# A hybrid encoder layer on one NeuronCore: the attention and state-space loop rewritten around float32r scores, column-tiled values and decay rows brought by DMA

## The chip, the core and the metric

The kernel runs on one NeuronCore of a Trainium2 chip. The metric is the device time in microseconds (us) of one execution. Three runs of the kernel before gave 1171.43, 1172.59 and 1172.86 us, a median of 1172.59 us. All arrays are float32 in HBM.

## What is computed

One encoder layer over two sequences of width 1024: a prompt of 256 tokens (2 tiles of 128) and a sample of 512 tokens (4 tiles). The part that the change touches, cut from the reference:

```python
sc = einsum("bqkgd,bskd->bkgqs", q * hd**-0.5, k)      # 8 query heads, 2 key heads, hd 64
pr = softmax(sc, axis=-1)
o  = einsum("bkgqs,bskd->bqkgd", pr, v)

a_cum = cumsum(a)                                       # per head, forward and backward
decay_in = exp(where(lower, a_cum[l] - a_cum[s], -inf))
cb = einsum("bclgn,bcsgn->bgcls", cc, bc)               # 2 groups of 4 heads, 128 states
y_diag = einsum("bgcls,bgrcls,bcsgrp->bclgrp", cb, decay_in, x * dt)
y_off  = einsum("bclgn,cbgrpn,bgrcl->bclgrp", cc, prev, exp(a_cum))
```

Before it stand an input LayerNorm and the projections of q, k, v, z, x, B, C and dt; behind it the output projection, a LayerNorm, an expert-choice mixture of 16 experts with a gated per-layer input, and a last LayerNorm.

## The kernel before, in words

Each engine has its own program (the blocks `sync`, `gpsimd`, `scalar`, `vector`, `tensor`); it runs its instructions in the order written and waits on semaphores. PSUM is one tensor `ps` of 8 banks.

The projections end with six z tiles (`group`, L1526; z branch L1550). Between them TensorE forms the running sums of the decay (`cumulate`, L1599), turns x and B to token-major (`x_token_major`, L1609) and computes 16 chunk states (`chunk_state`, L1615). With the last eight of these `qk_turn` (L1637) transposes q and k; ScalarE copies them into `qT` and into `kz`, a copy of k with the other key head's rows set to zero (L836 to L845; the memset is GpSimd's, L607).

Then comes the loop of interest, written out by hand in each block over 48 attention units (tile, query head) with one state-space unit (tile, group) for every four of them, so 12 in all: L1743 (TensorE), L888 (ScalarE), L1281 (VectorE), L646 (GpSimd).

- One attention unit: `scores` (L1652) is one float32 matmul of 256 columns (prompt) or 512 (sample); `row_max` (L1186) reduces it; `probabilities` (L847) takes the exponential and the row sum; VectorE takes the reciprocal of one column (L1291); `normalise` on GpSimd (L615) or `normalise_act` on ScalarE (L883) scales the row; `turn` (L1660) transposes it, VectorE copies it out (`pt_out`, L1193). After four units `pv` (L1674) multiplies with the values, at 128 rows of output of which `att_out` (L1201) copies 64.
- One state-space unit: `decay` (L1684) spreads the decay rows over the partitions with 16 float32r matmuls; `decays` (L856) takes eight Relus and two exponentials; `weights` (L1208) masks B times C, multiplies it with the decays in eight instructions and scales the carried state by the decay; `ssd_sums` (L621) and `gate` (L639) are on GpSimd; `cb` (L1700), `before` (L1710) and `y` (L1718) on TensorE; `y_out` (L1237) on VectorE, `squares` (L871) on ScalarE.

Behind the loop stand `mix_turn` (L1731) and `out_proj` (L1764), which needs the weights of `w_out` split in a high and a low part (`wout_high` L912, `wout_low` L1271). SyncE issues the weight loads in order (L492 to L519). Then follow the per-layer gate, the router, and a loop over the 16 experts (`gate_up` L1923, `down` L1951) whose matmuls use column tiles of 32 and whose weights (12.6 MB for an expert) are loaded one expert ahead.

## Time and profile before

| what | value |
|---|---|
| three runs, median | 1172.59 us |
| the profiled execution's own time | 1173.55 us |
| its span, first to last instruction | 1171.6 us |
| mean granted clock of TensorE, share of full speed | 0.965 |
| busy: PE / DVE / ACT / POOL | 1057.4 / 441.1 / 255.4 / 287.7 us |
| HBM read / written | 237.62 / 15.73 MB |

PE, DVE, ACT, POOL and SP are TensorE, VectorE, ScalarE, GpSimd and SyncE; PEld is TensorE's weight load. A line number points into the kernel; a line of a helper (L728 is ScalarE's copy, L1516 a transpose) gathers all its users. The chain of waits goes back from the last instruction to what released each step. PEclk is the granted clock as a share of 2.4 GHz. One float32 matmul is recorded as two instructions.

### The profile page before, as it was taken

To read this page: it belongs to the slowest core of one execution; us is meant where nothing else is said; L and a number is where in the kernel's file an instruction comes from. 1 tells how busy PE (TensorE), PEld (TensorE's weight loads), DVE (VectorE), ACT (ScalarE), POOL (GpSimd) and SP (SyncE) were. 2 spreads that over 40 slices of the span, in tenths; PEclk is the share of its full clock that TensorE was granted. 3 is DMA by queue.
4 is the path that set the end of the run, shared out by engine and by line. 5 is a ranking of instruction groups with operands and counts; after the bars stand their busy time and mean duration, and the time that the engine had idled before them with its cause. 6 is when DMAs were issued, how large, how long until landed. Compare 5 with 4: busy or idle time off the path is not lost.

```text
span 1171.6 us, 20620 instructions
## 1 busy us (share of the span) xinstructions
PE 1057.4 (90%) x8753; PEld 600.2 (51%) x8753; DVE 441.1 (38%) x872; ACT 255.4 (22%) x534; POOL 287.7 (25%) x311
## 2 busy tenths in 40 slices
PE   5999778878999899898999999999999999999940
PEld 3568667665565587665633334444443334444420
DVE  5436785447777876675100101111101101111018
ACT  1143334266556611320110000000000000000002
POOL 0006994234554200000100212221012212220134
PEclk9999998979999999999999999999999999999975
DMA  9010200200000531404189999999999999999854
GB/s 339 14 51 22 72 1 1 74 34 1 1 1 1 170 127 54 180 27 180 41 333 400 391 386 391 384 398 401 388 390 399 390 385 387 394 399 404 325 157 176
DMA packets 63116, 254.00 MB, mean 217 GB/s; under 512 B 7383, under 2 KB 15447, under 8 KB 46686
## 3 DMA queue, kind: packets, MB, share of 16 engines
q1 hardware_dynamic: 52542, 234.48, 51.3%
q0 software_dynamic: 10528, 18.88, 6.5%
q8 instruction: 31, 0.51, 0.2%
q14 instruction: 15, 0.12, 0.0%
HBM read 237.62 MB, written 15.73 MB: 216 GB/s over the span
## 4 chain that ended last, share of the span: by engine, by line
PE 67%; DVE 13%; DMA 9%; POOL 6%; issue 2%; ACT 2%; SPq 0%; DVEq 0%; POOLq 0%; ACTq 0%
PE ps L1933 24%; PE ps L1945 11%; DMA ring<-in_w_e_up 7%; PE ps L1574 4%; PE ps L1680 2%; PE ps L1695 2%; PE ps L1568 2%; PE ps L1828 1%; PE ps L1785 1%; PE ps L1787 1%; PE ps L1786 1%; PE ps L1813 1%; PE ps L1814 1%; PE ps L1815 1%; DVE xT L1467 1%
## 5 line engine op out<-in xcount | busy, mean ns | idle before, releaser
L1933 PE MATMUL ps<-ring,mix 128*32 128x512 f32 x1536 | 170.7, 592 | 2.1 <-DMA ring<-in_w_e_up 2.1
L1933 PE MATMUL ps<-late,mix 128*32 128x512 f32 x1536 | 171.1, 593 | 0.0
L1419 DVE TENSOR_TENSOR mix<-mix,ps 128x768 f32<-128x768 f32 x16 | 15.3, 954 | 323.0 <-ACT mix L996 323.0
L996 ACT ACTIVATE mix<-ps 128x768 f32<-128x768 f32 x16 | 13.0, 811 | 480.3 <-PE ps L1933 480.3
L1933 PEld LDWEIGHTS ps<-ring,mix 128*32 128x32 f32 x1536 | 49.6, 110 | 117.9 <-issue 111.9
L1933 PEld LDWEIGHTS ps<-late,mix 128*32 128x32 f32 x1536 | 48.1, 110 | 109.1 <-issue 106.8
L1945 PE MATMUL ps<-late,mix 128*32 128x256 f32 x1536 | 87.9, 385 | 2.8 <-DMA late<-in_w_e_down 2.8
L1945 PE MATMUL ps<-ring,mix 128*32 128x256 f32 x1536 | 85.9, 379 | 0.0
L1426 DVE TENSOR_SCALAR mix<-ps,att 128x256 f32<-128x256 f32 x48 | 20.3, 478 | 161.7 <-PE ps L1945 161.7
L683 POOL DMA_INDIRECT acc_rows<-mix,idx_now x48 | 75.0, 1562 | 20.5 <-POOL idx_now L691 10.7
L1945 PEld LDWEIGHTS ps<-late,mix 128*32 128x32 f32 x1536 | 49.9, 111 | 35.5 <-DVE mix L1413 3.2
L1945 PEld LDWEIGHTS ps<-ring,mix 128*32 128x32 f32 x1536 | 50.5, 110 | 32.3 <-issue 0.2
L688 POOL COPY idx_now<-idxT 96x1 int32 (+1 forms) x14 | 2.5, 182 | 221.1 <-PE ps L1911 221.1
L691 POOL COPY idx_now<-idx 128x3 int32 (+1 forms) x16 | 3.0, 186 | 194.5 <-DVE mix L1426 194.5
L1574 PE MATMUL ps<-ring,xT 128*128 128x512 f32 x96 | 45.2, 626 | 1.2 <-ACT xT L728 1.2
L1657 PE MATMUL ps<-xT 128*128 128x512 f32 (+1 forms) x96 | 45.0, 555 | 1.3 <-issue 1.3
L1548 PE MATMUL ps<-xl,wh 128*128 128x512 f32 (+1 forms) x128 | 44.0, 344 | 0.0
L1813 PE MATMUL ps<-ring_r,xT_r 128*128 128x512 f32 x96 | 40.4, 421 | 1.6 <-DVE cst L1359 1.6
L852 ACT ACTIVATE ring<-ps,att 128x512 f32<-128x512 f32 (+1 forms) x48 | 29.4, 612 | 48.9 <-DVE att L1190 48.8
L1099 DVE SCALAR_TENSOR_TENSOR late<-late,cw 128x770 f32<-128x770 f32 x32 | 39.2, 1227 | 0.9
L1671 PE MATMUL ps<-cst,ring 128*128 128x128 f32 x160 | 28.0, 291 | 11.3 <-DVE gb_in L1198 5.4
L1814 PE MATMUL ps<-late_r,xT_r 128*128 128x512 f32 x96 | 37.5, 391 | 0.0
(295 smaller groups left out, 1793.0 us busy)
## 6 DMA issues: line engine op xcount, KB each, us to landing
late<-in_w_e_gate SPq DMA_DIRECT2D x32, 1024.0 KB, 19.2
late<-in_w_e_up SPq DMA_DIRECT2D x32, 1024.0 KB, 21.3
ring<-in_w_e_gate SPq DMA_DIRECT2D x32, 1024.0 KB, 18.7
ring<-in_w_e_up SPq DMA_DIRECT2D x32, 1024.0 KB, 20.9
late<-in_w_e_down SPq DMA_DIRECT2D x16, 2048.0 KB, 22.3
ring<-in_w_e_down SPq DMA_DIRECT2D x16, 2048.0 KB, 22.2
ring<-in_w_in SPq DMA_DIRECT2D x3, 2048.0 KB, 9.0
late<-in_w_ple_gate SPq DMA_DIRECT2D x2, 2048.0 KB, 14.1
```

The costliest lines, as they stand in the source:

```text
L683: pool.indirect_dma_start(acc_quarters, bass.IndirectOffsetOnAxis(ap=idx_now[:, 1 + i:2 + i], axis=0), ye[:, i, :], None, compute_op=ALU.a ...
L852: nc.scalar.activation(prob[:, u % 4, 0:L], ps[:, u % 3, 0:L], ACT.Exp, bias=att[:, 0, u:u + 1], scale=HD ** -0.5, accum_out=att[:, 1, u:u ...
L1099: ins = nc.vector.scalar_tensor_tensor(conv[:, m, :], u_pad[:, m, j:j + CW], cw[:, m, j:j + 1], conv[:, m, :], ALU.mult, ALU.add)
L1548: nc.tensor.matmul(o, w_h, xl[:, k, a * P:(a + w) * P], start=False, stop=False)
L1568: last = nc.tensor.matmul(bank[:, 0:272], lhs[k], wkv[:, k, :], start=(k == 0), stop=(k == KD - 1))
L1574: last = nc.tensor.matmul(bank, lhs[k], slotk[0][:, k, :], start=(k == 0), stop=(k == KD - 1))
L1657: nc.tensor.matmul(ps[:, u % 3, 0:n * P], qT[:, h % 4, t * P:(t + 1) * P], kz[:, h // 4, a * P:(a + n) * P], start=True, stop=True).then_i ...
L1671: last = nc.tensor.transpose(ps[:, 3, b * P:(b + 1) * P], prob[:, u % 4, b * P:(b + 1) * P], ident)
L1813: nc.tensor.matmul(o, x_h, wpg_h[h][:, k, :], start=(k == 0), stop=False)
L1814: nc.tensor.matmul(o, x_h, wpg_l[h][:, k, :], start=False, stop=False)
L1933: last = nc.tensor.matmul(ps[32 * j:32 * (j + 1), GU + g, :].rearrange("p (w c) -> p w c", w=2), xeT[:, k, 32 * g:32 * (g + 1)], gu_w[q][: ...
L1945: last = nc.tensor.matmul(ps[32 * j:32 * (j + 1), DN + g, 0:256], src[:, k, 32 * g:32 * (g + 1)], dn_w[d][:, i, 256 * j:256 * (j + 1)], st ...
```

## The change

The 48 units become 24 pairs, one query head of each key head, and the loop runs over pairs; one state-space unit goes with two pairs.

- Scores: q and k are split into high and low float32r parts (`qh`, `ql`, `kh`, `kl`) as they are turned (`qk_low` on VectorE is new); each pair takes three steps of two float32r matmuls, one on partitions 0 to 63 and one on 64 to 127, into two banks. One `row_max` serves the pair.
- Values: the probabilities are no longer normalised. `pv` runs once for a tile: for each 128 keys two matmuls with 64 columns of values and two with 64 columns of ones, whose results are the row sums. `att_out` takes the reciprocal of 512 sums and multiplies 512 values by it. `pt_out` moves from VectorE to ScalarE.
- Banks: pairs and values take two slots of two banks in turn; the second pair after `pv(t)` waits for `att_out(t)`.
- Decay: the running sums are transposed once, written to HBM, and for each unit SyncE loads 1024 of them spread over 128 partitions (512 KB, two buffers). VectorE adds and clips (eight instructions), ScalarE takes one exponential of 1024, GpSimd multiplies 1024 by the masked B times C and adds the halves. The 12 matmuls of `cb` stand ahead of the loop.

```diff
+            sp.wait_ge(s_cro, 1)
+            sp.dma_start(cum_rows, cum_out).then_inc(s_crd, 16)
...
+            def load_cum(n):
+                t, g = ssd_units[n]
+                sp.dma_start(decs[n % 2].rearrange("p d h l -> p d (h l)"),
+                             bc(cum_units[t, g])).then_inc(s_decl[n % 2], 16)
...
+            load_cum(0)
             load_wout(2, 0)
+            sp.wait_ge(s_st, len(upd))
+            load_cum(1)
+            for n in range(2, NG):
+                sp.wait_ge(s_m, n - 1)
+                load_cum(n)
+            sp.wait_ge(s_sc, NU)
             sp.dma_start(gB[:], bc(A["ln1_g"][0])).then_inc(s_ln1, 16)
...
+            def decayed(n):
+                dec = decs[n % 2]
+                pool.wait_ge(s_edec, n + 1)
+                pool.wait_ge(s_cbs, n + 1)
+                ch.step(nc.gpsimd.tensor_tensor(dec, dec, cbT.unsqueeze(2).broadcast_to([P, 2, HPG, P]),
+                                                ALU.mult))
...
+                nc.gpsimd.tensor_tensor(msum, dec[:, 0], dec[:, 1], ALU.add).then_inc(s_m, 1)
...
+            for n in range(NG):
+                decayed(n)
+                if n:
+                    gate(n - 1)
+                ssd_sums(n)
...
+            for p in range(NPAIR + 1):
+                if p < NPAIR:
+                    probabilities(2 * p)
+                    probabilities(2 * p + 1)
+                    if p % 2 == 0:
+                        decays(p // 2)
+                if p:
+                    pt_out(2 * p - 2)
+                    pt_out(2 * p - 1)
...
+            def qk_low(t):
+                dve.wait_ge(s_qkh, t + 1)
...
+                nc.vector.scalar_tensor_tensor(ql(t), ps[:, b, :], HD ** -0.5, qh[:, t, :], ALU.mult, ALU.subtract)
+                nc.vector.tensor_tensor(kl[:, tc], ps[:, b + 1, 0:P], kh[:, tc], ALU.subtract).then_inc(s_qkT, 1)
...
+            def att_out(t):
+                b = slot_bank(("values", t))
+                dve.wait_ge(s_pv, t + 1)
+                ch.link(nc.vector.reciprocal(inv_sum, ps[:, b + 1, :]))
+                nc.vector.tensor_tensor(mix[:, t, 0:512], ps[:, b, :], inv_sum, ALU.mult).then_inc(s_ao, 1)
...
+                        last = nc.vector.tensor_scalar(v, v, d16(CSUB)[:, t, c:c + 1], d16(LDT)[:, t, c:c + 1],
+                                                       ALU.add, ALU.min)
...
+            for p in range(NPAIR + 2):
+                if p < NPAIR:
+                    row_max(p)
+                if p % 2 == 0 and p < NPAIR:
+                    exponents(p // 2)
+                if p % 4 == 2 and p >= 6:
+                    att_out((p - 6) // 4)
+                if p % 2 and p < NPAIR:
+                    carried(p // 2)
+                if p % 2 and p >= 3:
+                    y_out((p - 3) // 2)
...
+            ssd_low(0)
+            att_low(0)
+            wout_low(0, 1, 1)
+            att_out(NT - 1)
             group_var(EARLY, NG)
             wout_low(0, 0, 2)
...
+            def cum_turn():
+                pe.wait_ge(s_cums, 1)
+                nc.tensor.transpose(ps[0:NT * 16, 7, 0:P], dtw[:, ACUM, :], ident).then_inc(s_crT, 1)
...
+                for step, (q, k) in enumerate(((qh[:, t, jc], kh), (qh[:, t, jc], kl), (ql(t)[:, jc], kh))):
+                    for i in range(NKV):
+                        rows = slice(i * HD, (i + 1) * HD)
+                        last = nc.tensor.matmul(ps[:, b + i, 0:n * P], q[rows], k[rows, a * P:(a + n) * P],
+                                                start=(step == 0), stop=(step == 2))
...
+            for p in range(NPAIR + 1):
+                if p < NPAIR:
+                    scores(p)
+                if p % 4 == 1 and p >= 5:
+                    pv((p - 5) // 4)
+                if p % 2 == 0 and p < NPAIR:
+                    before(p // 2)
+                if p:
+                    turn(2 * p - 2)
+                    turn(2 * p - 1)
+                if p % 2 == 0 and p >= 2:
+                    y(p // 2 - 1)
+            mix_turn(0)
+            pv(NT - 1)
+            mix_turn(1)
```

## Rows read from the trace of the kernel before

**Rows 1.** The page, part 4: the chain that ended last, by engine.
```profile
PE 67%; DVE 13%; DMA 9%; POOL 6%; issue 2%; ACT 2%; SPq 0%; DVEq 0%; POOLq 0%; ACTq 0%
```

**Rows 2.** Stretches: us, busy PE PEld DVE ACT POOL, PEclk, DMA share, GB/s.
```profile
309.00:323.00 14.00, 13.32 (x68) 8.59 (x67) 10.00 (x29) 8.45 (x23) 7.12 (x8) 1.00 0.01 2
...
813.00:846.00 33.00, 33.00 (x399) 13.78 (x399) 3.15 (x6) 1.68 (x3) 6.01 (x6) 1.00 1.03 391
```

**Rows 3.** The chain of waits in the sample part: start, length, what.
```profile
317.31 3.43 PE ps L1680 x8
...
343.31 0.63 PE ps L1671 x4
343.94 0.87 PE ps L1714 x4
344.81 3.43 PE ps L1680 x8
...
349.10 0.84 PE ps L1722 x8
349.94 1.79 PE ps L1695 x16
```

**Rows 4.** Timeline ahead of the loop, VectorE and TensorE: the running sums, the third z tile.
```profile
192.94 0.26 DVE L1161 TENSOR_TENSOR dtw<-dtw 128x96 f32<-128x96 f32 x1
...
192.11 0.39 PE L1559 MATMUL ps<-zh,xh_a 128*128 128x512 f32 x1
```

**Rows 5.** The chain of waits ahead of the loop and at its start.
```profile
233.51 0.75 ACT xT L728 x2
...
236.77 0.67 PE ps L1657 x2
```

**Rows 6.** Groups of instructions in the loop, 237 to 400 us, by shape.
```profile
L1221 DVE SCALAR_TENSOR_TENSOR ring<-ring,dtw,late 128x128 f32<-128x128 f32 x96 | 26.3, 345 | 3.9 <-ACT ring L869 3.2
...
L852 ACT ACTIVATE ring<-ps,att 128x512 f32<-128x512 f32 x32 | 21.9, 684 | 38.3 <-DVE att L1190 38.3
L1189 DVE TENSOR_REDUCE att<-ps 128x1 f32<-128x512 f32 x32 | 21.8, 681 | 6.0 <-PE ps L1657 6.0
...
L626 POOL TENSOR_TENSOR ring<-ring 128x512 f32<-128x512 f32 x12 | 15.2, 1264 | 40.5 <-DVE ring L1221 40.5
...
L869 ACT ACTIVATE ring<-ring 128x512 f32<-128x512 f32 x24 | 15.1, 630 | 0.8
...
L643 POOL TENSOR_TENSOR mix<-late,mix 128x256 f32<-128x256 f32 x12 | 9.1, 754 | 37.1 <-DVE late L1242 37.1
...
L1232 DVE TENSOR_TENSOR ring<-ps,dtw 128x256 f32<-128x256 f32 x16 | 6.3, 415 | 0.0
```

**Rows 7.** Groups of VectorE over the whole run: a tensor_scalar, and reciprocals of growing length.
```profile
L1034 DVE TENSOR_SCALAR xa<-xa,mv,sd 128x1024 f32<-128x1024 f32 x12 | 9.8, 813 | 0.4
...
L1291 DVE RECIPROCAL att<-att 128x1 f32<-128x1 f32 x48 | 7.4, 153 | 0.6 <-ACT ring L852 0.6
...
L1093 DVE RECIPROCAL qks<-qks 128x10 f32<-128x10 f32 x6 | 1.3, 216 | 11.1 <-ACT qks L807 11.1
...
L1138 DVE RECIPROCAL dtw<-dtw 128x96 f32<-128x96 f32 x1 | 0.8, 754 | 0.0
```

**Rows 8.** Stretches (columns as in group 2): TensorE idle, and the clock after.
```profile
179.70:181.70 2.00, 0.00 (x0) 0.00 (x0) 1.90 (x4) 1.98 (x3) 1.84 (x4) 1.00 0.00 0
181.70:185.10 3.40, 1.61 (x7) 1.61 (x8) 3.29 (x5) 3.38 (x6) 3.17 (x5) 0.50 0.00 0
...
239.70:243.10 3.40, 1.48 (x8) 0.81 (x6) 1.60 (x7) 3.34 (x12) 0.93 (x1) 1.00 0.00 0
243.10:246.50 3.40, 2.08 (x4) 1.18 (x4) 3.20 (x13) 1.07 (x5) 0.96 (x1) 0.51 0.00 0
```

**Rows 9.** The chain at the end of the loop.
```profile
396.11 3.71 PE ps L1680 x8
...
399.84 0.69 DVE mix L1204
...
402.82 2.30 DVE ring_r L1273
...
406.42 0.23 PE ps L1786
```

**Rows 10.** DMA issues between 223 and 240 us: KB each, us to landing.
```profile
gB<-in_ln_g SPq DMA_DIRECT2D x1, 512.0 KB, 10.0
```

More of the change, by code:

```diff
@@ L257, in hymba_layer @@
         s_a = sem("s_a")
-        s_ar = sem("s_ar")
+        s_crT = sem("s_crT")
+        s_cro = sem("s_cro")
+        s_crd = sem("s_crd")
+        s_ldt = sem("s_ldt")
+        s_decl = [sem(f"s_decl{i}") for i in range(2)]
+        s_cbc = sem("s_cbc")
+        s_dsc = sem("s_dsc")
+        s_mm = sem("s_mm")
         s_cum = sem("s_cum")
@@ L373, in hymba_layer, with slot_bank, slot_free @@
         EARLY = 8
+        slots = []
+        for p in range(NPAIR):
+            slots.append(("pair", p))
+            if p % 4 == 1 and p >= 5:
+                slots.append(("values", (p - 5) // 4))
+        slots.append(("values", NT - 1))
+        slot_no = {e: k for k, e in enumerate(slots)}
+        def slot_bank(e):
+            return 2 * (slot_no[e] % 2)
+        def slot_free(e):
+            k = slot_no[e]
+            if k < 2:
+                return None
+            kind, i = slots[k - 2]
+            return (s_exp, 2 * i + 2) if kind == "pair" else (s_ao, i + 1)
         ple_units = [(h, t) for h in range(2) for t in range(NT)]
@@ L645, in _ @@
             pool.wait_ge(s_param, 16 * 9)
[L646 to L652 removed]
+            for n in range(NG):
[3 more added lines that the diff above has]
+                ssd_sums(n)
+            gate(NG - 1)
             for t in range(NT):
@@ new lines, in _, with row_max @@
+            for t in range(len(upd) // 4, NT):
+                qk_low(t)
+            def row_max(p):
+                L = seq_of[att_units[2 * p][0]][1] * P
+                b = slot_bank(("pair", p))
+                dve.wait_ge(s_sc, 2 * p + 2)
+                nc.vector.reduce_max(att[:, 0, 2 * p:2 * p + 2], ps[:, b:b + 2, 0:L], X,
+                                     negate=True).then_inc(s_max, 1)
+            def att_out(t):
[3 more added lines that the diff above has]
+                nc.vector.tensor_tensor(mix[:, t, 0:512], ps[:, b, :], inv_sum, ALU.mult).then_inc(s_ao, 1)
@@ L1635, in _, with cb @@
                         chunk_state(n)
+            def cb(m):
+                pe.wait_ge(s_projo, len(groups))
+                if m == 2:
+                    pe.wait_ge(s_cbc, 1)
+                for n in range(4 * m, 4 * m + 4):
+                    t, g = ssd_units[n]
+                    cc = conv_col(t)
+                    last = nc.tensor.matmul(ps[:, 4 + m % 2, (n % 4) * P:(n % 4 + 1) * P], conv[:, 4 + g, cc:cc + P],
+                                            conv[:, 6 + g, cc:cc + P], start=True, stop=True)
+                last.then_inc(s_cb, 1)
             def qk_turn(t):
@@ L1700, in cb, with pv @@
-            def cb(n):
+            def pv(t):
+                a, n = seq_of[t]
+                pe.wait_ge(s_pts, 8 * t + 8)
+                pe.wait_ge(*slot_free(("values", t)))
+                bank = slot_bank(("values", t))
+                for b in range(n):
+                    for i in range(NKV):
+                        rows = slice(i * HD, (i + 1) * HD)
+                        nc.tensor.matmul(ps[rows, bank, :], kvd[:, a + b, P + i * HD:P + (i + 1) * HD],
+                                         probT[i][:, b, :], start=(b == 0), stop=(b == n - 1))
+                    for i in range(NKV):
+                        rows = slice(i * HD, (i + 1) * HD)
+                        last = nc.tensor.matmul(ps[rows, bank + 1, :], ones[:, 0:HD], probT[i][:, b, :],
+                                                start=(b == 0), stop=(b == n - 1))
+                last.then_inc(s_pv, 1)
@@ L1701, in cb, with before @@
+            def before(n):
                 t, g = ssd_units[n]
```

330 lines of the change are left out of this document (124 added, 206 removed).

## The prediction

> **What bounds the kernel now.** I read the page's chain of waits first: TensorE has 67% of it [rows 1]. By stretch, TensorE is busy 13.3 of 14.0 us while a state-space unit of the sample runs, and 33.0 of 33 us for an expert, where the DMA engines are also full at 391 GB/s [rows 2]. The experts' loads are released by TensorE's progress, and the first ones by the end of the front part, so a microsecond won or lost in the attention loop moves the rest whole. I therefore compare three stretches with the old ones: head (to the first score), loop (to the end of the last `pv`), tail (to the second half of the first `out_proj`). The old loop starts at 236.77 [rows 5] and its last `pv` ends at 396.11 + 3.71 = 399.82 [rows 9]: 163.05 us. Two units of the sample, one tile, take 344.81 - 317.31 = 27.50 us [rows 3], nearly all of it TensorE work.
>
> **Head.** It has two new waits. `cum_turn` stands behind the second z tile and needs the running sums. The third z tile now starts at 192.11 and the sums are there at 193.20 [rows 4]; with the transpose I take +1.0 us (0 to 2.5). In the turning of q and k, ScalarE makes 0.75 us of copies for a tile [rows 5]; now VectorE must also subtract 512 and 128 columns out of PSUM, about 0.68 + 0.25 = 0.9 us (the 512-column read of PSUM is 0.68 [rows 6]), in the middle of the updates of the carried state, and only this frees the bank for the tile after next. The 12 `cb` matmuls and their three copies stand in the same queues, ahead of the first `qh`. Following the order in the code, VectorE meets qk_low(0) after the tenth chunk state and waits for ScalarE, which waits for cb(1); every later tile costs ScalarE 0.85 and VectorE 0.9 plus 0.85 of state update; qk_low(5) ends 7.5 us later than the first score of before. **Head +7.5 us** (+4 to +10). The memset of `kz` goes, behind ScalarE's wait for `cb`: nothing. SyncE's new steps (a 48 KB store, 12 loads of 512 KB): a load of 512 KB among 2.5 MB of others landed in 10.0 us [rows 10], alone it should take less than half; each is issued when the sums of the unit before last are done, a full unit (7 us or more) ahead of its use: nothing, and up to 3 us a unit if it takes 10. ln1's two loads move behind the loop, some 40 us ahead of use: nothing.
>
> **Loop, what goes.** For a unit of the sample TensorE loses 1.79 us of decay matmuls [rows 3] and most of 4 x 0.86 us of float32 scores; the Relus, the scaling of probabilities and 48 small reciprocals go; VectorE's copies go to ScalarE, which has room (8.5 of 14 us busy [rows 2], of which the Relus are a part).
>
> **Loop, what comes.** Prices, each from its nearest row:
> - `pv` for a tile: 16 matmuls of 512 columns with 64 output rows. One is 3.43 / 4 = 0.857 us. An expert has 96 of 512 and 96 of 256 columns, 123 us one by one, and takes 33 [rows 2], so column tiles run side by side; two at once gives 16 x 0.857 / 2 = 6.86 us, as much as the two old `pv`.
> - Scores of a pair: 6 float32r matmuls at 0.23 [rows 9], 1.4 us one by one, 0.7 side by side. No row shows row tiles; column tiles are nearest, so I take 0.7. At half clock 1.4.
> - `row_max` of 1024: 2 x 0.68 less one start of 0.15 = 1.2 us [rows 6, 7].
> - `exponents`: a tensor_scalar of 1024 takes 0.81 [rows 7], of 128 between 0.2 and 0.345 (the old one with two tensors [rows 6]); eight, issued back to back, 1.9 us; with the mask 2.3.
> - `att_out`: the reciprocal of 1, 10 and 96 columns takes 0.153, 0.216 and 0.754 [rows 7], 6.3 ns for each column; 512 columns give 0.15 + 511 x 0.0063 = 3.37 us, and with the product of 0.68 **4.05 us** (lower bound 1.4, if the 96 columns were mostly waiting for GpSimd). The Trainium skill, "VectorE: DVE Perf Modes", section "First, the fixed hardware budget", gives the reciprocal a repeat count of 8; at the 0.96 GHz it states that is an estimate of 4.3 us, and the sum would be 6 x 0.9 = 5 us longer. By that rule the row of 96 should be 0.95; the rows decide, and I keep 3.37.
> - GpSimd: 1024 products 2 x 1.26 = 2.5, sum 1.26, gate 0.75, three more of 256 about 2.1 [rows 6]: 6.6 us a unit, less than the unit. ScalarE's exponential of 1024: 0.63 + 0.43 = 1.06.
>
> **A tile of the sample, step by step**, from the start of `pv(t)` with 0.1 to 0.2 us from engine to engine. TensorE: `pv` to 6.9, two turns (0.63 each [rows 3]) to 8.1, scores to 8.8. VectorE: `row_max` 9.0 to 10.2, `exponents` and mask to 12.4, `att_out` to 16.5. TensorE meanwhile does `before` (0.87), two turns and `y` (0.84), is done at 11.8, and the next scores need the bank of `att_out`: **it stands idle for 4.8 us**. What an idle stretch does is in the rows: after 2.0 us with nothing and after 3.4 us with 1.48 busy the granted clock is 0.5, the 1.2 GHz level, for the next 3.4 us [rows 8]. So scores to 18.0, turns to 19.8, scores to 21.2. VectorE: `row_max` to 22.5, `exponents` to 25.2 (0.8 more, because GpSimd works in the same stretch), ScalarE's exponential to 26.3, its copies to 27.45, and the next `pv` starts at **27.5 us: the same as before**. With 2.4 GHz throughout it would be 25.9.
>
> **The whole loop.** Fill to pv(0), five pairs, with `y` waiting for the whole chain of a unit (1.9 + 1.1 + 2.5 + 1.3 us): 17.5. pv(0) to pv(1), mostly prompt with 256 columns and the same `att_out`: 21.5. pv(1) to pv(2): 27.5 less half a `pv`, 24. Then 27.5 twice. The last stretch has only turns after pair 23: 23.5. pv(5): 6.9. Sum 17.5 + 21.5 + 24 + 55 + 23.5 + 6.9 = 148.4, **loop -14.7 us**. The gain is in the prompt's tiles and at the end, where the values no longer trail two groups behind.
>
> **Tail.** Old: from 399.82 over a 0.69 us copy to `wout_low`, which ends at 402.82 + 2.30, so 5.3 us [rows 9]. New: VectorE has att_out(5), 4.05, then `wout_low` of the half that is needed, 2.3, with small steps 6.4; and two `mix_turn` stand behind instead of ahead, 0.9. **Tail +2.0 us.**
>
> **Sum.** 7.5 - 14.7 + 2.0 = -5.2 us. It is made against the profiled execution (span 1171.6, time 1173.55, 0.1% above the median), 1168.4 there and 1172.6 - 5.2 = **1167.4 us** against the median.
>
> **Rivals.** (a) *The clock holds and the pairs stream.* The old sample loop stays at 1.00 with 0.7 us idle a unit [rows 2]; if 4.8 us of idleness doesn't lower it, or the turns count as work, the loop is 15 + 19 + 22.3 + 2 x 25.9 + 22 + 6.9 = 137.0 and the total -16.6: 1156. Against it: rows 8.
> (b) *Slower: the clock stays low up to `pv`.* Place: TensorE between the wait for `att_out` and the next `pv`. At 1.2 GHz it has scores three times (4.2), four turns, `before` and `y` to do, about 11 us from 16.6 on, as long as the VectorE chain beside it; then `pv` also starts at half speed and a tile takes about 29.5. It decides if more than one stretch of the kind in rows 8 follows each idle one. Loop 18.5 + 24 + 27 + 59 + 25 + 8.5 = 162; total -1 + 7.5 + 2 = +8.5: 1181. For it: in the old prompt part the clock stayed at half beyond 246.5 with TensorE busy.
> (c) *The row tiles don't run side by side*, so the scores don't become what the change says, or TensorE pays at each switch between tile shapes. 0.7 us on the path about twice in a tile, +1.4 x 4 or 5: total about 0 to +1: 1173. The old trace has only column tiles. The Trainium skill, "TensorEngine Tiling (Array Packing)", section "Key Properties", says that changing the tiling mode drains TensorE; no row prices this for row tiles.
>
> **Chances.** Forecast (-11 to -2.4) 0.39; (a) 0.17; (c) about unchanged 0.14; (b) 0.30. A difference within 0.2% (2.3 us) is about what a measurement of this kernel can't tell from no change. So faster 0.56, same 0.14, slower 0.30. The range takes in (a) with a head of only +4 and leaves out a tenth on each side: 1152 to 1187; the likeliest case alone is 1161 to 1170.
>
> **What would show it.** Right: TensorE idle 4 to 5 us once in each sample tile, released by the product in `att_out`; a reciprocal of 512 near 3.4 us; the granted clock below 1 behind it; first score near 244 us; pv(2) to pv(3) near 27.5 us; experts unchanged at 33 us. Wrong: a short reciprocal (then faster by up to 16 us), scores of 1.4 us at full clock, `exponents` waiting for the DMA, or GpSimd's products longer than 3 us, which would hold `y` and with it TensorE.

## The result, and the profile after

The changed kernel takes **1185.99 us** (median of four runs, 1183.91 to 1187.37) against 1172.58 us for the kernel before on the same chip: ratio 1.0115, 95% interval 1.0097 to 1.0133. It is 13.4 us slower; the forecast was 5 us faster, and 1185.99 lies inside the range of 1152 to 1187. The profiled execution took 1185.17 us, its span is 1183.4 us, 11.8 more than the span before.

Four marks cut the spans into the same stretches: the first score, the end of the last `pv`, the first turning of the normed rows (`x1_turn`), the first expert matmul. The kernels e1 to e14 are the experiments below.

| us | head: to first score | loop: to end of last pv | tail: to first x1_turn | to first expert | rest | span |
|---|---|---|---|---|---|---|
| before | 236.8 | 163.1 | 32.3 | 159.1 | 580.4 | 1171.6 |
| changed | 246.5 | 155.3 | 40.8 | 159.0 | 581.8 | 1183.4 |
| difference | +9.7 | -7.7 | +8.5 | -0.1 | +1.4 | +11.8 |
| forecast | +7.5 | -14.7 | +2.0 | 0 | 0 | -5.2 |
| e1 copy for reciprocal | 243.8 | 148.6 | 36.3 | 159.0 | 581.7 | 1169.4 |
| e2 att_out first | 244.4 | 148.4 | 41.0 | 159.0 | 581.5 | 1174.2 |
| e3 mix turns | 244.9 | 155.5 | 38.4 | 160.6 | 581.5 | 1180.8 |
| e4 idle filled | 246.8 | 156.9 | 41.3 | 159.0 | 581.3 | 1185.2 |
| e5 head order | 242.7 | 156.0 | 41.0 | 159.1 | 581.8 | 1180.6 |
| e8 GpSimd later | 244.1 | 159.7 | 40.5 | 159.2 | 581.0 | 1184.5 |
| e9 exponents earlier | 243.2 | 145.2 | 40.5 | 159.1 | 581.1 | 1169.1 |
| e10 all orders | 243.3 | 145.3 | 30.8 | 160.5 | 579.7 | 1159.6 |
| e11 tail order | 246.6 | 157.4 | 33.4 | 159.1 | 581.5 | 1177.9 |
| e12 mask later | 246.3 | 161.0 | 41.0 | 159.0 | 580.3 | 1187.6 |
| e13 fill kept busy | 244.5 | 154.7 | 40.9 | 159.1 | 581.5 | 1180.6 |
| e14 busy ahead of pv | 243.0 | 148.7 | 30.8 | 157.4 | 581.4 | 1161.4 |

(The forecast's tail ended at the second half of the first `out_proj`; what lies behind that it put at nothing.) The stretch ahead of the experts is 159.0 to 159.2 us in all kernels but e3, e10 and e14, so what the front wins or loses up to the first `x1_turn` does reach the end nearly whole. The stretches scatter from one profile to the next: kernels with the same code ahead of the loop differ by up to 3.6 us in the first score, and the unchanged loop of e11 took 2 us more.

The page's parts 1 and 4 of the changed kernel, engine totals and the chain that ended last by engine, to read beside [rows 1]:
```profile
PE 1036.0 (88%) x8690; PEld 580.5 (49%) x8690; DVE 427.7 (36%) x716; ACT 229.9 (19%) x400; POOL 283.1 (24%) x299
...
PE 62%; DVE 16%; DMA 12%; POOL 5%; issue 2%; ACT 2%; SPq 0%; DVEq 0%; ACTq 0%; POOLq 0%
```
TensorE's busy time fell from 1057.4 to 1036.0 us. On the chain TensorE fell from 67% to 62% and VectorE rose from 13% to 16%. Three of TensorE's five points are the experts' first matmuls (24% before, 21% now), whose code is the same and where the chain now runs over DMA instead (9% before, 12% now); so the shares alone don't tell what the change did, and the stretches have to.

One tile of the sample, the chain of waits of the changed kernel (start, length, what), to read beside [rows 3]:
```profile
313.69 1.08 PE ps L1758 x4
...
320.77 1.03 PE ps L1746 x8
321.80 0.94 PE ps L1735 x6
...
322.77 1.22 DVE att L1251
323.99 2.05 DVE late L1267 x8
...
326.37 3.28 DVE late L1257
...
329.68 0.70 DVE mix L1258
...
330.42 1.65 PE ps L1735 x6
332.07 1.90 PE ps L1746 x8
...
336.84 2.41 DVE ring L1267 x8
...
341.35 1.08 PE ps L1758 x4
```
From `pv` to `pv` it is 341.35 - 313.69 = 27.66 us, the next 27.65; before it was 27.50. Between 322.77 and 330.38 the chain is on VectorE alone, and most of it is the reciprocal of L1257. Six scores take 0.94 us at full speed, then 1.65.

The same tile by stretch (us, busy PE, PEld, DVE, ACT, POOL, PEclk, DMA share, GB/s), then the wait ahead of `pv(4)` and that `pv`, to read beside [rows 8]:
```profile
325.40:330.40 5.00, 0.07 (x1) 0.00 (x0) 4.93 (x6) 2.42 (x5) 3.11 (x2) 0.88 0.00 0
330.40:336.00 5.60, 5.58 (x21) 3.73 (x22) 2.60 (x5) 2.24 (x4) 1.99 (x4) 0.50 0.32 97
336.00:341.35 5.35, 3.46 (x27) 2.75 (x25) 5.35 (x14) 3.35 (x6) 2.22 (x3) 1.00 0.00 0
341.35:348.40 7.05, 7.05 (x33) 2.24 (x33) 0.38 (x2) 1.50 (x4) 5.37 (x6) 1.00 0.25 76
...
366.50:369.00 2.50, 0.02 (x2) 0.00 (x1) 2.50 (x7) 2.08 (x4) 0.95 (x1) 1.00 0.00 0
369.00:377.80 8.80, 8.80 (x33) 2.69 (x34) 0.29 (x2) 4.39 (x7) 4.65 (x5) 0.81 0.00 0
```
TensorE stands idle for 5 us, then works at 0.50, the 1.2 GHz level, and is back at 2.4 GHz when the next `pv` starts. `pv(4)`, behind a wait of 2.5 us, got 0.81 and took 8.8 us instead of 7.1.

The fill, the chain from the first score to the first `pv`:
```profile
246.46 1.03 PE ps L1735 x6
...
248.31 2.05 DVE ring L1267 x8
...
252.31 5.46 DVE late L1267 x8
...
262.05 3.29 DVE ring L1267 x7
...
267.48 0.90 PE ps L1758
```
It took 21.0 us. The eight additions of a unit's exponents, 2.05 us for the first unit, took 5.46 and about 3.6 for the next two.

The tail, the chain of the changed kernel behind the last `pv`, to read beside [rows 9]:
```profile
401.82 3.37 DVE late L1257
...
406.12 1.90 ACT ring_r L775
408.05 2.30 DVE ring_r L1325
410.49 0.77 PE ps L1842
411.25 0.43 PE ps L1843
...
414.88 0.24 PE ps L1843
```
VectorE's timeline ahead of the first `x1_norm` (start, length, engine, line, what, idle time before and its releaser):
```profile
434.24 0.69 DVE L1315 TENSOR_TENSOR xT_r<-ps,xT_r 128x512 fp32r<-128x512 f32 x1 [4.65 <-ACT xT_r L775]
...
435.78 1.21 DVE L1378 SCALAR_TENSOR_TENSOR xa<-xa,ps 128x1024 f32<-128x1024 f32 x1
```
The same engine in the kernel before, at `wout_low` of the half that is needed, at the first `x1_norm` and at the reciprocal behind it, which waits for a root on ScalarE:
```profile
402.82 2.29 DVE L1273 TENSOR_TENSOR ring_r<-ring,ring_r 128x2048 fp32r<-128x2048 f32 x1 [2.08 <-ACT ring_r L728]
...
420.07 1.22 DVE L1325 SCALAR_TENSOR_TENSOR xa<-xa,ps 128x1024 f32<-128x1024 f32 x1 [2.30 <-PE ps L1787]
...
428.52 0.16 DVE L1033 RECIPROCAL sd<-sd 128x1 f32<-128x1 f32 x1 [5.48 <-ACT sd L955]
```
TensorE's timeline at the first `x1_turn` and the first expert:
```profile
442.62 0.64 PE L1855 MATMUL ps<-cst,xa 128*128 128x128 f32 x4
...
601.60 1.92 PE L1991 MATMUL ps<-late,mix 128*32 128x512 f32 x16
```
The same two marks of TensorE in the kernel before:
```profile
432.12 1.08 PE L1798 MATMUL ps<-cst,xa 128*128 128x128 f32 x8
...
591.18 2.35 PE L1933 MATMUL ps<-late,mix 128*32 128x512 f32 x20
```

### The profile page after: what moved, and what is told of

It is laid out like the page before. It is cut to its first block, busy times and chain, and to the rows that moved or that the text cites. A ratio compares the mean times of both kernels' runs of the same rounds, so it can differ in the third digit from the quotient of the medians.

```text
span 1183.4 us, 20169 instructions
## 1 busy us (share of the span) xinstructions
PE 1036.0 (88%) x8690; PEld 580.5 (49%) x8690; DVE 427.7 (36%) x716; ACT 229.9 (19%) x400; POOL 283.1 (24%) x299
## 4 chain that ended last, share of the span: by engine, by line
PE 62%; DVE 16%; DMA 12%; POOL 5%; issue 2%; ACT 2%; SPq 0%; DVEq 0%; ACTq 0%; POOLq 0%
PE ps L1991 21%; PE ps L2003 11%; DMA ring<-in_w_e_up 7%; PE ps L1627 4%; DMA late<-in_w_e_down 2%; PE ps L1621 2%; PE ps L1735 2%; PE ps L1758 2%; DVE late L1257 2%; PE ps L1762 2%; DMA late<-in_w_e_up 2%; PE ps L1885 1%; DVE late L1148 1%; PE ps L1842 1%; PE ps L1843 1%
## 5 line engine op out<-in xcount | busy, mean ns | idle before, releaser
L730 POOL DMA_INDIRECT acc_rows<-mix,idx_now x48 | 74.7, 1557 | 20.5 <-POOL idx_now L738 10.7
L1251 DVE TENSOR_REDUCE att<-ps 128x2 f32<-128x1024 f32 (+1 forms) x24 | 25.1, 1045 | 53.5 <-PE ps L1735 53.5
L1870 PE MATMUL ps<-ring_r,xT_r 128*128 128x512 f32 x96 | 40.5, 421 | 1.6 <-DVE cst L1412 1.6
L1735 PE MATMUL ps<-kh,qh 64*128 64x512 f32 (+1 forms) x48 | 14.6, 606 | 27.8 <-DVE mix L1258 26.0
L1872 PE MATMUL ps<-ring_r,mix_r 128*128 128x512 f32 x96 | 37.4, 390 | 0.0
## 6 DMA issues: line engine op xcount, KB each, us to landing
ring<-in_w_e_up SPq DMA_DIRECT2D x32, 1024.0 KB, 21.5
late<-in_w_ple_gate SPq DMA_DIRECT2D x2, 2048.0 KB, 14.7
```

Of the source, the lines that this page charges most:

```text
L730: pool.indirect_dma_start(acc_quarters, bass.IndirectOffsetOnAxis(ap=idx_now[:, 1 + i:2 + i], axis=0), ye[:, i, :], None, compute_op=ALU.a ...
L1251: nc.vector.reduce_max(att[:, 0, 2 * p:2 * p + 2], ps[:, b:b + 2, 0:L], X, negate=True).then_inc(s_max, 1)
L1735: last = nc.tensor.matmul(ps[:, b + i, 0:n * P], q[rows], k[rows, a * P:(a + n) * P], start=(step == 0), stop=(step == 2))
L1870: nc.tensor.matmul(o, x_h, wpg_h[h][:, k, :], start=(k == 0), stop=False)
L1872: nc.tensor.matmul(o, x_l, wpg_h[h][:, k, :], start=False, stop=False)
```

## The experiments

All edits are made to the changed kernel. Their times stand against its 1185.99 us, their ratios against the kernel before run beside them (1173.5 to 1174.1 us, 0.9 to 1.5 us above its time beside the changed kernel). Where the interval of a ratio overlaps that of the changed kernel, 1.0097 to 1.0133, the two totals aren't told apart, and only the stretches speak.

**e1: a copy in place of the reciprocal.**
```diff
-                ch.link(nc.vector.reciprocal(inv_sum, ps[:, b + 1, :]))
+                ch.link(nc.vector.tensor_copy(inv_sum, ps[:, b + 1, :]))
```


> Leaves out the division by the row sums: the reciprocal of 128x512 in att_out becomes a copy of the same size, so its output is the values times their sums. In the changed kernel the reciprocal takes 3.35 us and TensorE stands idle for 4.95 us in each sample tile ahead of the scores that need its bank; a copy of 512 columns out of PSUM takes about 0.68 us. Theory A (the reciprocal stands on the path: it holds the bank that TensorE waits for): each of the five att_out of the loop and the one behind it gives back 2.67 us, the idle stretch shrinks to about 2.3 us, total 1186 - 16 = 1170 us, and if the clock then stays full down to 1164. Rival B (the rest of VectorE's work, row_max and exponents, sets the length of a tile anyway): less than 5 us in all, 1181 to 1186.

Measured: 1172.60 us, ratio 0.9993 [0.9983, 1.0003]: 13.4 us less. The total is nearly A's, but the stretches say where it came from: head -2.7 (the scatter), loop -6.7, tail -4.5. In the loop five times 2.67 = 13.4 us had been taken away, and half came back:
```profile
320.60:327.65 7.05, 6.87 (x46) 4.76 (x46) 6.01 (x12) 4.14 (x9) 5.86 (x6) 1.00 0.23 77
327.65:330.30 2.65, 0.00 (x0) 0.00 (x0) 2.65 (x8) 2.07 (x4) 0.93 (x1) 0.80 0.00 0
330.30:340.20 9.90, 9.88 (x33) 2.88 (x33) 0.36 (x2) 1.51 (x4) 5.39 (x6) 0.71 0.17 54
```
(stretches of e1). The scores now run at full clock, but a wait of 2.65 us remains ahead of `pv`, and `pv` runs at 0.71 in 9.9 us. The last four `pv` of the loop take 8.8, 9.9, 8.6 and 9.0 us where the changed kernel has 7.1, 7.1, 8.8 and 7.1: 6.2 us. So the reciprocal is on the path, as A says, and the clock behind the next wait takes back nearly half.

**e2: att_out ahead of row_max and exponents.**
```diff
+                if p % 4 == 2 and p >= 6:
+                    att_out((p - 6) // 4)
                 if p < NPAIR:
                     row_max(p)
                 if p % 2 == 0 and p < NPAIR:
                     exponents(p // 2)
-                if p % 4 == 2 and p >= 6:
-                    att_out((p - 6) // 4)
```


> att_out goes ahead of row_max and exponents in VectorE's order of the same step; the work is the same. Theory A (the bank is held by the order on VectorE, not by its amount of work): TensorE's idle stretch of 4.95 us ahead of the scores goes, a sample tile takes 23 us where it took 27.65, the loop 136 us where it took 155.4, total about 1166 us. Rival B (row_max and exponents come 4 us later, and with them the exponentials, the turns and y, so that the wait only moves to the turns): a tile stays above 26 us and the total above 1178.

Measured: 1176.09 us, ratio 1.0040 [1.0021, 1.0060]: 9.9 us less, the loop 148.4 instead of 136. A tile takes 25.9 us. Its chain:
```profile
316.74 3.37 DVE late L1257
...
320.82 1.13 DVE att L1251
...
325.00 0.59 ACT late L775
...
325.72 1.94 PE ps L1746 x8
```
The wait ahead of the scores is gone, as in A; a new one of 3.46 us stands ahead of the turns, as in B. It is ScalarE's copy of the pair before, queued behind the exponential of the decays, which waits for the exponents. Both theories held in part.

**e3: the mix turns into more banks.**
```diff
+        def mix_bank(t):
+            return t % 2 if t < 4 else t - 2
...
             out_proj(0, 0)
             mix_turn(2)
-            out_proj(1, 0)
             mix_turn(3)
-            out_proj(0, 1)
+            out_proj(1, 0)
             mix_turn(4)
-            out_proj(1, 1)
             mix_turn(5)
+            out_proj(0, 1)
+            out_proj(1, 1)
```


> Two more banks (2 and 3) for the turned state-space outputs of tiles 4 and 5, and the order out_proj(0,0), mix_turn 2 and 3, out_proj(1,0), mix_turn 4 and 5, out_proj(0,1), out_proj(1,1). In the changed kernel the stretch from the second half of the first out_proj to the first x1_turn is 5.2 us longer than before, because VectorE's subtractions for tile 5 stand ahead of the first x1_norm and wait for mix_turn(5), which stands behind out_proj(1,0) and out_proj(0,1) and is followed by out_proj(1,1). Theory A (this order costs the 5.2 us): first x1_turn about 5 us earlier, total 1181 us. Rival B (VectorE's amount of work there, or TensorE's half clock, sets it): less than 1.5 us, 1185 to 1187.

Measured: 1183.46 us, ratio 1.0095 [1.0077, 1.0113]: 2.5 us less, half of A's; the totals aren't told apart. The tail is 2.4 us shorter, where the other kernels with this tail have 40.5 to 41.3, and 1.6 of it is lost again between `x1_turn` and the experts.

**e4: the idle stretch filled.** The added matmuls compute nothing that is used.
```diff
+                if p % 4 == 3 and 7 <= p < NPAIR:
+                    for _ in range(10):
+                        nc.tensor.matmul(ps[:, 7, 256:512], ident, cst[:, 0:2 * P], start=True, stop=True)
                 if p < NPAIR:
                     scores(p)
```


> Ten matmuls of 128x128 by 256 columns in float32 into an unused half bank, ahead of the scores that wait for att_out, from pair 7 on: about 4.3 us of work at full clock, less than the idle stretch of 4.95 us. Nothing else is changed. Theory A (the idle stretch is paid twice, once as a wait and once as the half clock behind it: scores 0.43 us a step instead of 0.23, two turns 1.97 us instead of 1.09): with the stretch filled, the granted clock stays at 1.00 and a sample tile is 1.5 to 2.5 us shorter; total 1175 to 1180. Rival B (VectorE's chain beside it, row_max, exponents, exponential, copies, is as long, so the clock of these steps is free): the clock stays at 1.00 and the tile at 27.6; total 1185 to 1188.

Measured: 1184.72 us, ratio 1.0098 [1.0081, 1.0115]; the loop took 156.9 us. Stretches of a tile: the fillers, the steps behind them, the wait ahead of `pv`, and `pv`:
```profile
327.40:332.10 4.70, 4.63 (x23) 3.76 (x22) 4.67 (x7) 2.50 (x6) 2.63 (x2) 1.00 0.00 0
332.60:339.65 7.05, 6.85 (x46) 4.77 (x46) 6.01 (x12) 3.39 (x6) 3.24 (x5) 1.00 0.22 77
339.65:342.30 2.65, 0.00 (x0) 0.00 (x0) 2.65 (x8) 2.06 (x4) 0.93 (x1) 0.97 0.00 0
342.30:351.00 8.70, 8.68 (x33) 2.63 (x34) 0.36 (x2) 1.52 (x4) 5.39 (x6) 0.81 0.17 61
```
The total isn't told apart from the changed kernel's, as B says. B holds, with an addition. The steps behind the filled stretch run at 2.4 GHz and end early, and TensorE then waits 2.65 us for VectorE's and ScalarE's chain; behind that wait `pv` gets 0.81. In the changed kernel the half clock fell on steps that had that chain beside them; here it falls on `pv`, which has nothing beside it. The clock of those steps was free, the order of the waits was not.

**e5: the head's order.**
```diff
-                if n > len(upd) // 2 and n % 2:
-                    qk_low((n - len(upd) // 2) // 2)
-            for t in range(len(upd) // 4, NT):
+            for t in range(NT):
                 qk_low(t)
...
-                if n % 2 and turned < NT:
+                if n % 2 and turned < 2:
                     qk_turn(turned)
```


> On VectorE the subtractions qk_low stand behind the whole update of the carried state instead of between its steps, and TensorE turns only two tiles of q and k between the chunk states, the rest behind them. Theory A (the head's 9.7 us come from VectorE waiting for ScalarE's copies in the middle of the state update, 2.6 and 2.8 us for the first two tiles, while TensorE waits for VectorE): first score about 4.5 us earlier than 246.5, total 1181.5 us. Rival B (the turns and copies themselves, one tile after the other through two banks, take the time wherever they stand): first score within 1.5 us of 246.5, total 1185 to 1187.

Measured: 1182.27 us, ratio 1.0076 [1.0060, 1.0093]: 3.7 us less. From the third z tile to the first score it took 50.6 us; the changed kernel 53.1 in its profile and 52.1 to 53.6 with the same code elsewhere. So 1.5 to 3 us belong to the order, less than A's 4.5. What stays of the head, some 6 us against the 44.7 that this stretch took before, is B's: the turns, copies and subtractions, one tile after the other through two banks.

**e8: GpSimd's first product later.**
```diff
                 dec = decs[n % 2]
+                if n == 0:
+                    pool.wait_ge(s_dsc, 2)
                 pool.wait_ge(s_edec, n + 1)
```


> GpSimd's first product of the loop waits until the eight tensor_scalar of the second unit are done; otherwise the changed kernel. In the changed kernel these eight instructions with the mask took 5.53 us at 252 to 258 us, against 2.13 for the first unit, while GpSimd made its product (2.35) and sum (1.26) of 1024. Theory A (VectorE's instructions are held while GpSimd works on its own in the same stretch): the eight take 1.9 to 2.2 us. Rival B (they wait for something else, as the DMA that brings the decay rows): still 4 us or more. The total is not what is asked; the fill gets no shorter, since the mask now waits for GpSimd.

Measured: 1186.35 us (one run). VectorE's timeline, the eight additions of the first and of the second unit:
```profile
245.87 2.13 DVE L1269 TENSOR_SCALAR ring<-ring,dtw 128x128 f32<-128x128 f32 x8
...
249.87 2.13 DVE L1269 TENSOR_SCALAR late<-late,dtw 128x128 f32<-128x128 f32 x8
```
A holds: 2.13 us with GpSimd quiet, 5.53 with GpSimd at work on its products. In the changed kernel the first of the second eight began at 252.22 and took 1.79 us, where the shortest took 0.33; it ended as GpSimd's product did, which had begun before it:
```profile
251.58 2.35 POOL L666 TENSOR_TENSOR ring<-ring,late 128x1024 f32<-128x1024 f32 x1 [17.05 <-ACT ring L923]
```
So the instruction had started and was held, which a late DMA doesn't do. The Trainium skill, "SBUF — State Buffer", section "🔬 SBUF: two separate sides", says that a VectorE instruction in a two-port mode, or with two inputs in SBUF against a GpSimd instruction that reads SBUF, shares one pair of ports with GpSimd, which the one that starts first holds for its whole length while the other is fully blocked. The two times agree with it; no run here shows which mode the additions use. The fill, 22.0 us, got no shorter: the mask waited 3.85 us for GpSimd.

**e9: the exponents a step earlier.** e2, with `exponents` and `decays` moved:
```diff
+                if p % 2 and p + 1 < NPAIR:
+                    exponents((p + 1) // 2)
...
-                    if p % 2 == 0:
-                        decays(p // 2)
+                    if p == 0:
+                        decays(0)
                 if p:
                     pt_out(2 * p - 2)
                     pt_out(2 * p - 1)
+                if p % 2 and p + 1 < NPAIR:
+                    decays((p + 1) // 2)
```


> As e2 (att_out ahead of row_max), and in addition the eight tensor_scalar of a unit's exponents run a step earlier on VectorE, where it stood idle for 5.5 to 6.8 us under pv, the mask stays in its place, and ScalarE's exponential of the decays moves to the end of the step before, behind the copies of the turned probabilities, which waited behind it for 3.5 us in e2. The work is the same. Theory A (the two idle stretches of TensorE in a tile, ahead of the scores and ahead of the turns and of pv, are made by the order on VectorE and ScalarE; with none left the clock also stays up): a sample tile is TensorE's own work, about 19.5 to 21 us where the changed kernel takes 27.65 and e2 25.9; total 1154 to 1162 us. Rival B (the amount of work on VectorE and GpSimd, with their waits for each other, sets the tile): still 24 us or more, total 1170 or above.

Measured: 1173.07 us, ratio 0.9995 [0.9985, 1.0005]: 12.9 us less, no difference from the kernel before. A tile takes 23.5 us, so B. e10 has the same loop (145.3 and 145.2 us); a tile of e10 by stretch:
```profile
330.60:354.00 23.40, 17.98 (x110) 10.42 (x110) 21.49 (x32) 11.57 (x23) 12.61 (x13) 0.97 0.14 46
```
and VectorE and GpSimd in e10's timeline at its start:
```profile
330.77 5.08 DVE L1270 TENSOR_SCALAR late<-late,dtw 128x128 f32<-128x128 f32 x8
...
328.70 2.35 POOL L669 TENSOR_TENSOR ring<-ring,late 128x1024 f32<-128x1024 f32 x1 [2.20 <-DVE late L1277]
```
VectorE is busy 21.5 of 23.4 us. The same instructions took it 15.9 to 16.3 us a tile in the changed kernel; moved under `pv`, the eight additions of both units of a tile meet GpSimd's product, sum and smaller products and take 5.08 and 5.17 us instead of 2.1 to 2.5, which is the whole difference. The new bound is VectorE; by e8 some 5.6 us of its time in a tile is waiting for GpSimd.

**e10: all the orders together.** e9, e3, e5 and the tail of e11.

> e9 together with e3 (mix turns into more banks), with the head of e5 (below) and with a tail in which the subtraction of the first half of w_out's rows 0 to 511 and the variance of the last groups stand ahead of the last att_out on VectorE, and the copy for them ahead of the last squares on ScalarE. All of the computation is done. Theory A (each of head, loop and tail is held by an order of the work, and what each gives adds up): e9 less 2.5 (e3) less 4 (head) less 6 (the second half of the first out_proj no longer waits 5.4 us): 1142 to 1150 us, below the kernel before. Rival B (the experts' loads or VectorE's row of work behind the loop take it back): less than 5 us below e9.

Measured: **1164.55 us, ratio 0.9933 [0.9909, 0.9957]**: 21 us below the changed kernel and 0.7% below the kernel before. It is 14.5 us short of A's 1150: some 11 because e9 missed its own forecast, and the rest because against e9 it gives 8.5 us, not 12.5, nearly all in the tail (40.5 to 30.8).

**e11: the tail's order alone.**
```diff
+            act.wait_ge(s_pt, NU)
+            wout_high(0, 0)
             squares(NG - 1)
             group_root(EARLY, NG)
-            act.wait_ge(s_pt, NU)
-            wout_high(0, 0)
...
             wout_low(0, 1, 1)
-            att_out(NT - 1)
-            group_var(EARLY, NG)
             wout_low(0, 0, 2)
+            group_var(EARLY, NG)
+            att_out(NT - 1)
```


> Only the order behind the loop is changed: on VectorE the subtraction for the first half of w_out's rows (wout_low(0,0), 2.30 us) and group_var stand ahead of the last att_out (4.05 us), on ScalarE the copy for it ahead of the last squares and group_root. In the changed kernel TensorE then waits 5.36 us in the middle of the first out_proj for that subtraction, which stood behind ScalarE's copy, which stood behind group_root, which waited for group_var behind att_out. Theory A (this queue behind the last att_out is what lengthened the tail, and what follows is released by it): the end of the last pv to the first x1_turn, 40.9 us, falls by 5 to 7 us; total 1179 to 1181 us. Rival B (the tail is held by VectorE's later work, ssd_low and att_low of tile 5 ahead of the first x1_norm, which a shorter wait only lets TensorE meet sooner): less than 2 us; 1184 to 1186, and e10's shorter tail needs both edits together.

Measured: 1179.21 us, ratio 1.0039 [1.0024, 1.0054]: 6.8 us less, although this profile's loop took 2.1 us more. The tail fell from 40.8 to 33.4. A holds: the first `out_proj` runs without its wait of 5.36 us, its second half runs at full clock (0.23 us a matmul, where the changed kernel has 0.43 behind the wait), and everything behind it moves with it. The longer loop is mostly one `pv` at the low clock: `pv(2)` took 8.8 us and its tile 29.3.

**e12: the mask of the second unit later.** e8, and the second unit's mask behind `row_max(3)`:
```diff
                 if p % 2 == 0 and p < NPAIR:
                     exponents(p // 2)
+                    if p != 2:
+                        masked(p // 2)
+                if p == 3:
+                    masked(1)
```


> In the fill of the loop GpSimd's first product waits for the eight tensor_scalar of the second unit (as in e8), and the mask of that unit moves behind row_max of pair 3, so that VectorE does not wait for GpSimd there. The work is the same. Theory A (the 3.4 us that these eight instructions lost beside GpSimd, 5.53 against 2.13, are what made the fill 21.0 us where 17.5 was forecast): first score to first pv 18 to 19 us, total about 1183.5. Rival B (the fill is held by GpSimd's own chain of products, sums and the y behind them, which starts 0.5 us later here): 21 to 22 us, total 1185.5 to 1187.

Measured: 1188.87 us, ratio 1.0129 [1.0109, 1.0148]; the fill took 24.2 us. Neither number was right. GpSimd's first product began 2.8 us later than in the changed kernel (254.35 against 251.58), not 0.5, because it waited for all eight additions; `y(0)`, which stands in TensorE's queue ahead of the next scores, waited 4.67 us for it instead of 1.57. The fill goes B's way, but this doesn't clear A: the collision only moved to the third unit, whose eight additions took 5.18 us here and 3.83 in the changed kernel. The total isn't told apart from the changed kernel's.

**e13: TensorE busy in the fill.** Four of e4's matmuls ahead of the first score, and four each ahead of `y(0)` and `y(1)`:
```diff
+            pe.wait_ge(s_sts, len(upd))
+            keep_busy(4)
             pe.wait_ge(s_cbc, 3)
...
                 if p % 2 == 0 and p >= 2:
+                    if p == 4:
+                        pe.wait_ge(s_yo, 1)
+                    if p <= 4:
+                        keep_busy(4)
                     y(p // 2 - 1)
```


> The changed kernel with matmuls of 128x128 by 256 columns into an unused half bank where TensorE waits around the first pairs: four ahead of the first score (it waits 1.8 us there) and four each ahead of y(0) and y(1); in the profile of the filled idle stretch (e4) one took 0.45 us. Asked: what makes the fill 21.0 us where 17.5 was forecast. In the changed kernel its mean granted clock is 0.58 and TensorE is busy 16.0 of 21.0 us in it. Theory A (half clock: at full clock the same work would be some 9.3 us, and part of that lies on the path): the clock of the fill rises above 0.8 and first score to first pv falls to 18 to 19.5 us; total 1183 to 1184. Rival B (the chain through GpSimd's products and ScalarE's copies holds it, as e12 suggests, and TensorE's speed there is free): the clock rises and the fill stays at 20.5 to 22 us; total 1185 to 1187.

Measured: 1182.27 us, ratio 1.0073 [1.0057, 1.0090]. The fill by its stretch in e13:
```profile
244.50:264.90 20.40, 15.03 (x92) 11.20 (x92) 17.86 (x37) 9.57 (x23) 11.05 (x10) 0.92 0.16 52
```
The clock rose from 0.58 to 0.92 and the fill fell by 0.6 us only (it is 21.0 in the changed kernel, e2, e3, e4, e5 and e11), a little below B's 20.5: B for the fill. The total is some 3 us below B's; the head of this profile is 2 us shorter, within the scatter, so that part is not settled.

**e14: TensorE busy ahead of pv.** e10 with
```diff
-                pe.wait_ge(s_pts, 8 * t + 8)
                 pe.wait_ge(*slot_free(("values", t)))
                 bank = slot_bank(("values", t))
+                for _ in range(4 if t < NT - 1 else 0):
+                    nc.tensor.matmul(ps[:, bank, 0:256], ident, cst[:, 0:2 * P], start=True, stop=True)
+                pe.wait_ge(s_pts, 8 * t + 8)
```


> e10 with four such matmuls into the bank that pv will write, after that bank is free and ahead of the wait of pv for the copies of the probabilities (not ahead of the last pv). In e10 TensorE waits 1.6 to 3.8 us there, and pv(4) then took 9.76 us and pv(5) 8.86 us against 7.08 for those at full clock. Theory A (that wait is what lowers the clock of the pv behind it): pv(4) takes 7.1 us, total 2 to 4 us below e10, 1160 to 1163 us. Rival B (VectorE, busy 21.5 of 23.4 us in a tile of e10, sets the length of a tile, and what pv wins TensorE waits for elsewhere; or the filler itself delays pv by as much): within 1.5 us of e10 or slower.

Measured: 1163.24 us, ratio 0.9937 [0.9907, 0.9968]: no difference from e10 that these runs can tell. `pv(4)` with its fillers, in e10 without and in e14 with them:
```profile
354.00:363.80 9.80, 9.77 (x33) 2.90 (x34) 4.90 (x9) 4.42 (x7) 3.78 (x5) 0.72 0.00 0
```
```profile
359.00:368.00 9.00, 9.00 (x41) 3.71 (x42) 5.83 (x12) 5.33 (x9) 4.71 (x5) 1.00 0.01 2
```
With the fillers (1.99 us) the clock is 1.00 and `pv` itself takes 7.1 us, as A says of the clock at this place. It isn't so everywhere: `pv(3)`, 7.1 us in e10, took 8.2 here, because its fillers began behind a wait of 2.53 us for the bank and the low clock fell on them and on it. The bank comes free late, so the fillers stand ahead of `pv` and cost what they give, B's second half: two tiles of this profile take 25.0 and 25.5 us against 23.5 in e10, the stretch ahead of `pv(5)` 23.0 against 25.7.

## Why the prediction was wrong

It missed by 11.8 + 5.2 = 17.0 us of span, and the sign with it. That 1185.99 lies inside the range is no merit of the forecast's mechanism: the range reached up there for rival (b). By its own steps:

**Head: right in kind, 2.2 us short.** The third z tile starts 1.3 us later (forecast 1.0). The turning of q and k costs 8.4 us (forecast 6.5); 1.5 to 3 us of this are its order on VectorE and TensorE (e5). Nine profiles with this head have the first score between 243.2 and 246.8, mean 245.2; the forecast was 244.3.

**A tile of the sample: right in this profile.** 27.66 and 27.65 us against 27.5, with the parts as forecast: the reciprocal 3.35 us (forecast 3.37), TensorE idle 4.95 (4.8) until the product of `att_out`, the half clock behind it, the full clock again at `pv`. `row_max` took 1.22 (1.2), `exponents` 2.13 (1.9), a full-speed `pv` 7.1 (6.9). The Trainium skill's repeat count of 8 for the reciprocal, "VectorE: DVE Perf Modes", section "First, the fixed hardware budget", gives the prediction's estimate of 4.3 us; the measured 3.35 sides with the rows of short reciprocals. What the step left out is a `pv` at the low clock: in other profiles of the same tile one fell inside it, and it took 29.3 us (`pv(2)` in e11, `pv(3)` in e8).

**The whole loop: the terms for its two ends were too small; 7.0 us.** The fill took 21.0 us instead of 17.5, `pv(0)` to `pv(1)` 22.3 instead of 21.5, the last stretch ahead of `pv(5)` 25.7 instead of 23.5; the other terms are within 0.3.

In the fill the step that failed is the price of `exponents` beside GpSimd: the prediction gave it 0.8 us more in one place of a steady tile; in the fill it was about 3.4 and 1.6 us more, twice on the chain. That GpSimd makes these additions longer is shown by e8. That the fill would take 17.5 us without it is not shown: e8 and e12 made GpSimd wait, which cost as much or more (22.0 and 24.2 us), and e12 moved the collision to the next unit. The clock of 0.58 there is 0.6 us of it (e13). Not tried: the product on another engine.

In the last stretch the step that failed is the low clock, which the prediction priced for the scores and turns behind the wait for `att_out` only. Here 1.7 of the 2.2 us are `pv(4)` at 0.81 behind its wait of 2.5 us. Where it falls differs from profile to profile: in e5 `pv(4)` took 7.1 us, the low clock then lasted until the last turns, `y` and `mix_turn` (4.2 us instead of 2.4), and the stretch took 25.8 us all the same.

**Tail: +8.5 instead of +2.0; four terms.**
- Up to the second half of the first `out_proj` it takes 408.05 + 2.30 - 401.82 = 8.53 us against 5.3: +3.2, where the prediction had 6.4 - 5.3 = +1.1. It let `wout_low` follow `att_out` at once. In the trace ScalarE's copy of 1.90 us, which waits for `group_var` behind `att_out`, stands between. The old 5.3 us hold the same wait (2.08 us); the prediction left it out of the new sum.
- TensorE waits 5.36 us ahead of that half and then runs ten matmuls at 0.43 us instead of 0.23: 4.2 us instead of 2.3, +1.9, put at nothing. Behind the old wait of 1.66 us, and in e1 behind 2.70, they ran at 0.23.
- Two `mix_turn` stand behind instead of ahead: +0.9, as forecast.
- The order on VectorE: +2.5. Four `mix_turn` now stand between the `out_proj`, VectorE's subtractions for tiles 3 to 5 wait for them in turn (4.65 us each at the last two), and they stand ahead of the first `x1_norm`. Before, that one waited 2.30 us for its matmuls and the reciprocal behind it 5.48 us for ScalarE; this room took up the first 5.2 us of the delay. The prediction didn't follow what waits for VectorE behind the others.

The parts agree with the experiments: e3 undoes only the last term, and its tail is still 6.1 us longer than before, 3.2 + 1.9 + 0.9; in e1 the reciprocal's 2.7 us and the 1.9 us of low clock go, and its tail is 4.5 us shorter; e11 undoes the first two (its second half starts 3.2 us behind the last `pv`, even earlier than the old 5.3) and ends 1.1 us above the kernel before; e10 ends 1.5 us below it.

**"A microsecond won or lost in the attention loop moves the rest whole": this failed, by 5.3 us**, the last three terms. It holds from the first `x1_turn` on (159.0 and 159.1 us), not from the end of the loop.

**Rest: +1.4 us** in the experts, forecast at nothing. The experiments have 579.7 to 581.8 there without a pattern; it stays open.

**The rivals.** (a) fell: the clock did drop. (c) fell: pairs of row tiles run side by side, six scores in 0.94 us where one by one at 0.23 they would need 1.4. What of the 0.24 us above the forecast's 0.7 is a switch between tile shapes isn't separated. (Its sum comes to +0.4 to +1.8 us, not 0 to +1; nothing hangs on it.) (b) named the side that came, but not its place: its loop of 162 us was 155.3, and its tail was the forecast's. Its mechanism, a `pv` at the low clock, cost the changed kernel one `pv` in this profile (1.7 us) and one more in that of e11; it cost more in e1, e4 and e9, where the first wait was gone or filled. That its total of 1181 lies near the measured time is luck. What made the kernel slower was a loop that won half of what was forecast, a tail that lost 8.5 us where 2.0 was forecast, and a head 2.2 us longer than forecast.

## What to carry to other kernels

Follow the order behind a loop as closely as the order in it: list for each engine what stands ahead of the first instruction that the next stage waits for, and check that a microsecond at the loop's end really reaches it. When work moves to VectorE, look at what GpSimd does in the same stretch, for the same eight instructions cost 2.1 or 5.5 us. When a chain of waits is repriced for a new kernel, carry every wait of the old one over, or say why it goes. And when one wait of TensorE is removed, look at the next wait: the clock that the first one cost is then paid behind the second, perhaps on matmuls with nothing beside them.

## What the runs showed of the hardware

- The reciprocal on VectorE stays linear up to 512 columns: 3.35 us for 128x512, on the line through 1, 10 and 96 columns of [rows 7].
- Eight tensor_scalar of 128x128 in SBUF took 2.13 us alone and up to 5.62 (e13) beside GpSimd's products and sums, and GpSimd's product of 1024 columns took 2.35 us beside them and 2.34 alone.
- Matmuls with 64 rows of input and two row tiles run side by side, as do two column tiles of 64: in e4 the six scores of a pair start within 0.56 us and are done 0.96 us after the first began.
- The lower clock came behind waits of 2.65 us also where TensorE had worked at 1.00 for 6.9 of the 7.05 us ahead of them (e1, e4). The length of the wait alone doesn't tell: `pv` ran into it behind 1.78 us (`pv(2)` of e11) and stayed clear of it behind 2.27 us (`pv(4)` of e5).
